# Running the two directions of a chunked delta rule in step instead of two steps apart

### Which function is being tuned?

```
def gated_delta_chunked(q, k, v, beta, g):            # chunks of 64 rows, 8 heads of 64
    ...
    a_kk = jnp.where(strict, jnp.einsum("bhnid,bhnjd->bhnij", k_beta, k) * decay, 0.0)
    t_inv = lax.linalg.triangular_solve(eye + a_kk, eye, left_side=True, lower=True, unit_diagonal=True)
    u = jnp.einsum("bhnij,bhnjd->bhnid", t_inv, v * beta[..., None])
    w = jnp.einsum("bhnij,bhnjd->bhnid", t_inv, k_beta * jnp.exp(gcum)[..., None])
    qk = jnp.einsum("bhnid,bhnjd->bhnij", q, k) * decay
    ...
    def step(state, inp):
        qd, kd, ui, wi, qki, gt = inp
        v_new = ui - jnp.einsum("bhcd,bhde->bhce", wi, state)
        o = jnp.einsum("bhcd,bhde->bhce", qd, state) + jnp.einsum("bhcj,bhje->bhce", qki, v_new)
        state = state * gt[..., None, None] + jnp.einsum("bhcd,bhce->bhde", kd, v_new)
        return state, o
    _, o = lax.scan(step, state0, xs)

def bidir_gated_deltanet(q, k, v, beta, g):
    fwd = gated_delta_chunked(q, k, v, beta[:, :, 0], g[:, :, 0])
    flip = lambda t: jnp.flip(t, axis=1)
    bwd = flip(gated_delta_chunked(flip(q), flip(k), flip(v), flip(beta[:, :, 1]), flip(g[:, :, 1])))
    return fwd + bwd
```

### Which lines change?

The two directions of `units` run in the same steps: the delay of two steps is taken away on every engine, so that each call of `units` has 34 steps in place of 36. The two banks with the products of keys and queries (`kq`), which both directions read, go back to the rotation as soon as they are written, in place of five steps later in the second direction. In the first `chain` the plugs stand at steps 2, 3, 6, 7, 10, 11, 14, 15 in place of 0, 1, 4, 5, 8, 9, 12, 13.

```diff
-        units = lambda g: abreast(self.units(l, g, 0), delayed(self.units(l, g, 1), 2))
+        units = lambda g: abreast(self.units(l, g, 0), self.units(l, g, 1))
         fill = itertools.chain(attention(), project(1, (0, 1)))
         beside(abreast(scalars, begun, delayed(project(0, (1,)), 0)), fill, 1, 1)
         beside(plugged(units(0), plug, (0, 1, 4, 5, 21, 22)), fill, 1, 1)
-        beside(plugged(self.chain(l, 0), plug, (0, 1, 4, 5, 8, 9, 12, 13)), fill, 1, 1)
+        beside(plugged(self.chain(l, 0), plug, (2, 3, 6, 7, 10, 11, 14, 15)), fill, 1, 1)
...
             last.then_inc(*self.up("pe_unit", both, "kq"))
+            for e in range(2):
+                self.give((both, "kq", e), *[("vec_unit", (l, g, jp, s), "q", e) for s in range(2)])
         yield
         yield
         ps = self.take((key, "AT"))
...
         yield
-        if r == 1:
-            for e in range(2):
-                self.give((both, "kq", e), *[("vec_unit", (l, g, jp, s), "q", e) for s in range(2)])
         yield
...
-                together(self.units(l, g, 0), delayed(self.units(l, g, 1), 2))
+                together(self.units(l, g, 0), self.units(l, g, 1))
                 self.chain(l, g)
```

### Where does the old version spend its time?

How to read it: one execution, slowest core, us unless ns; L and a number is a source line. 1 busy time by engine, 2 the same in 40 slices (tenths; PEclk the granted TensorE clock), 3 DMA queues, 4 the chain that set the end, 5 groups by cost and what they waited for, 6 DMA issues and landing times.

```text
span 3266.6 us, 59920 instructions
## 1 busy us (share of the span) xinstructions
PE 3134.2 (96%) x25776; PEld 2480.1 (76%) x25776; DVE 1881.7 (58%) x3058; ACT 1410.9 (43%) x2478; POOL 426.6 (13%) x428
## 2 busy tenths in 40 slices
PE   8899999999999999999999999999999989999999
PEld 5687778888876777878888876767788767676887
DVE  6576657756467676657745665554444655535443
ACT  5645324433246544234423355554433455444432
POOL 0051430000000332500000001121200001203010
PEclk9999999999999999999999999999999999999999
DMA  5001104333332001123333242212132232121223
GB/s 176 28 22 47 41 28 129 100 97 97 97 117 76 21 29 60 36 76 113 97 97 97 87 130 84 88 40 72 58 91 77 89 105 88 46 71 59 83 76 100
DMA packets 80216, 255.03 MB, mean 78 GB/s; under 512 B 11344, under 2 KB 13008, under 8 KB 78928
## 3 DMA queue, kind: packets, MB, share of 16 engines
q1 hardware_dynamic: 79952, 251.19, 24.7%
HBM read 238.08 MB, written 6.29 MB: 75 GB/s over the span
## 4 chain that ended last, share of the span: by engine, by line
PE 77%; DVE 10%; ACT 8%; issue 2%; DMA 2%; POOL 1%; SPq 1%; ACTq 0%; DVEq 0%; POOLq 0%
PE psum L534 74%; PE psum L710 3%; DVE s_wlo L1981 2%; ACT s_tmp L1277 1%; DVE s_xb L1981 1%; ACT s_whi L1277 1%; DVE s_tmp L1984 1%; DMA s_stage<-w 1%; ACT s_E L1277 1%; DVE s_ffy L1984 1%; POOL s_xb L2698 1%; SPq L2832 1%; ACT L1287 1%; DVE psum L1981 0%; ACT L1277 0%
## 5 line engine op out<-in xcount | busy, mean ns | idle before, releaser
L534 PE MATMUL psum<-s_h,s_whi 128*128 128x512 f32 (+1 forms) x4576 | 1453.6, 399 | 14.1 <-DVE s_wlo L1981 6.8
L534 PEld LDWEIGHTS psum<-s_h,s_whi 128*128 128x128 f32 (+1 forms) x4576 | 845.7, 188 | 226.7 <-issue 33.9
L534 PE MATMUL psum<-s_h,s_wlo 128*128 128x512 f32 (+1 forms) x2288 | 895.0, 391 | 0.0
L1981 DVE TENSOR_TENSOR s_wlo<-s_stage,s_whi 128x1024 fp32r<-128x1024 f32 (+2 forms) x468 | 532.5, 1140 | 358.0 <-ACT s_whi L1277 357.2
L1277 ACT ACTIVATE s_whi<-s_stage 128x1024 fp32r<-128x1024 f32 (+2 forms) x468 | 450.0, 966 | 279.9 <-DMA s_stage<-w 80.4
L534 PEld LDWEIGHTS psum<-s_h,s_wlo 128*128 128x128 f32 (+1 forms) x2288 | 430.0, 188 | 94.7
L534 PE MATMUL psum<-s_ffa,s_whi 128*128 128x512 f32 x704 | 217.5, 390 | 4.6 <-DVE s_ffa L1981 4.6
L2698 POOL TENSOR_TENSOR s_xb<-s_xb,s_cstm 64x512 f32<-64x512 f32 x64 | 101.0, 1577 | 897.6 <-DVE s_xb L1981 893.4
L2730 POOL TENSOR_SCALAR s_E<-s_E,s_inv,s_g 128x128 f32<-128x128 f32 (+3 forms) x128 | 77.0, 612 | 1058.2 <-DVE s_inv L2089 1043.5
L1984 DVE SCALAR_TENSOR_TENSOR s_ffy<-psum,s_pcol,s_ffy 128x511 f32<-128x511 f32 x176 | 131.7, 748 | 110.8 <-ACT s_ffy L1277 107.7
L1277 ACT ACTIVATE s_E<-psum,s_nm 128x256 f32<-128x256 f32 (+3 forms) x224 | 114.6, 516 | 174.8 <-DVE s_nm L2067 139.5
(11 more groups left out here) (307 smaller groups left out, 4365.5 us busy)
## 6 DMA issues: line engine op xcount, KB each, us to landing
s_stage<-w SPq DMA_DIRECT2D x192, 512.0 KB, 3.7
s_stage<-wup SPq DMA_DIRECT2D x88, 512.0 KB, 3.6
s_stage<-wo SPq DMA_DIRECT2D x32, 512.0 KB, 3.6
s_stage<-wdn SPq DMA_DIRECT2D x32, 512.0 KB, 3.6
s_stage<-wdn SPq DMA_DIRECT2D x16, 384.0 KB, 3.1
spill<-s_x SPq DMA_DIRECT2D x2, 2048.0 KB, 8.9
s_stage<-woa SPq DMA_DIRECT2D x16, 256.0 KB, 2.6
s_x<-spill SPq DMA_DIRECT2D x2, 2048.0 KB, 7.9
```

The source lines that it names most:

```text
L534: return self.e.matmul(out, left, right, start=first, stop=last, skip_group_check=True)
L1981: return self.e.tensor_tensor(out, a, b, op)
```

### How fast was the old version?

| | |
|---|---|
| time, median of 3 runs | 3271.62 us (3268.41 to 3275.04) |
| the profiled execution | 3268.41 us, span 3266.6 us |
| TensorE busy | 3134.2 us (96%) |
| VectorE busy | 1881.7 us (58%) |
| ScalarE busy | 1410.9 us (43%) |
| GpSimd busy | 426.6 us (13%) |
| granted TensorE clock, mean | 0.997 |
| chain of waits: TensorE, VectorE, ScalarE | 77%, 10%, 8% of the span |

### What was predicted before the run?

TensorE was taken to bound the chunk stages, so the change could only add to or take from its 38 us idle there. About -8 us gained plus 4 us lost gave -4 us: 3268 us, range 3254 to 3284.

### Did it help?

The kernel now needs 1.1% more time.

The changed kernel takes 3303.3 us (3300.07 to 3306.69) against 3270.54 us before, medians of four runs each: it is 33 us slower, where 3268 us was forecast. Over all its 21 runs (3300.07 to 3310.82 us, median 3306.69) the ratio is 1.0108, 95% interval 1.0096 to 1.012, which is 35 us.

A forecast was written before the change was run, and what follows sets the result against it.

The forecast's parts named there:

- The doubled preparation is nearly covered: Joint preparation: GpSimd's masks, back to back from 347.4 to near 362 us, nearly hidden by TensorE's work up to 358.8 us.
- The gain of 1 us in each of eight preparations: Inversion rounds of both directions start together, so waits such as 1.38 us for VectorE may shrink; about -8 us.
- The loss of 0.5 us at each end of the units: At eight unit ends six banks are filled at once, then four more asked for; about +4 us.
- that of nothing to 1 us for the moved plugs and filling steps: Two fill steps per call move from units to chain, and plugs shift; counted as nothing or 1 us.
- The other side that the prediction named: Key-query banks return too early, stopping TensorE 1.5 to 2 us in eight preparations: 3284 us; slower by over 0.2%: 0.23.

### Why was the prediction wrong?

The forecast was 3268 us, no difference to speak of; the kernel took 3303.3 us, 33 us more than the 3270.5 us before.

**The main cause** is the preparation of both directions at once. With the directions two steps apart one direction's masks and VectorE work run under the other's matmul rounds; in step both directions ask for them at the same moment, and TensorE has nothing else in its order. The two stages of the change, one in each layer, became 28.2 us longer (708.1 to 736.3 us): TensorE's idle time went from 38.2 to 58.0 us, and its matmuls took 8.4 us longer. Its waits for VectorE's working tiles of the preparation went from 10.7 to 33.2 us. With one full mask on GpSimd in place of each pair of half masks (which leaves out the crossing of the halves) the kernel took 20.9 us less in step (3303.3 to 3282.4 us) but only 6.7 us less with the directions apart (3272.3 to 3265.6 us), so that some 14 us of the loss (13 to 18 us by the ratios) are GpSimd's queue. With the keys' multiplications two rounds later in VectorE's order it took 10 us less (3293.0 us). The two overlap: with both, and the decayed queries later too, it took 3279.4 us, only 3 us below the masks alone (5 us by the ratios to the kernel before).

**"The doubled preparation is nearly covered"** is the step that failed. The prediction put GpSimd's masks back to back, 15 us from the first to the last, and set them against TensorE's filling work. Their length was right: they ran from 358.9 to 374.4 us. Their start was not. It was taken from the kernel with the directions apart, where the first mask begins 6.4 us after the first decay matmul (340.98 and 347.40 us). In step VectorE does both directions' decay operations first, and it began 9.1 us after (349.84 and 358.90 us). The mask that the second direction's first product needs ended 21.5 us after that matmul (371.38 us), where the prediction's 359 us is 18.0 us after it, and TensorE came to that product at 369.85 us. The prediction also followed only GpSimd's output and not the engine between it and TensorE. VectorE runs its instructions in order. The first subtraction of the second direction stood behind one that waited for GpSimd, the subtractions for the second round behind two multiplications of 1.75 us, and TensorE waited 2.22 and 1.97 us where it had waited 0.39 and 1.38 us before. With the multiplications moved away the second of these waits was gone. With the subtractions reordered as well the kernel took 3293.4 us: nothing more came back, because GpSimd's own mask then ended the first wait. The two queues are nearly equally long, and only the lighter masks shortened it.

**VectorE's durations had no term**, and in the new order they grew where it mattered. In step VectorE's identity subtractions went from a median of 0.99 to 1.75 us and the keys' multiplications from 1.28 to 1.76 us, because they now ran beside GpSimd; instructions with an input in PSUM stayed at 0.68 us, and the decay operations, now ahead of all masks, went from 1.22 down to 0.68 us. The Trainium skill states on the page "SBUF — State Buffer", section "Who interferes with whom", that a VectorE instruction with two inputs in SBUF contends with a GpSimd instruction that reads SBUF, and that one with at most one input in SBUF, outside the 2-port modes, does not. The trace agrees in which instructions are hit, up to 1.78 us, and which are not, at most 0.69 us.

**The gain of 1 us in each of eight preparations**, from rounds that start together, did not come; the waits that were to shrink grew. **The loss of 0.5 us at each end of the units**, and that of nothing to 1 us for the moved plugs and filling steps, are not seen as waits of that kind: in the first layer TensorE was idle 3.15 us before and 2.94 us after in the second half's chain, and 3.1 and 4.2 us in the first half's. No run moved the plugs alone.

**The other side that the prediction named**, banks that come round before VectorE has read them, at 3284 us, had the direction right, and its mechanism is there but small: in one of the four preparations of a layer the transposition waited 1.4 us for the key-query bank. With these banks given back as late as before that wait was gone, and the kernel in step took 3304.4 us, no less than the 3303.3 us.

**The granted clock** was no term of the sum, which let the change add or take idle time alone. In the changed kernel's first layer the clock fell behind each of four waits of 2.06 to 3.28 us (it was 0.50, the level of 1.2 GHz, in 372 to 374 and in 420 to 422 us) and behind none that was shorter, while before it stood at 1.00 in both stages. It does not fall behind every such wait: with the keys' multiplications later and the subtractions reordered, it stayed at 1.00 behind a wait of 2.07 us. The same matmuls took 8.4 us longer in the two stages. With useless matmuls put into the waits, some 2 to 4 us of these 8 came back, at the price of a longer kernel (3314.7 us).

**What stays open.** With lighter masks, later keys and the decayed queries out of the way, the kernel in step (3279.4 us) is still 12.5 us slower than the one apart with the same alterations (3266.9 us). Its trace shows waits of 2.4, 2.1, 1.2 and 1.0 us in each layer for VectorE, ahead of the masks, about 6.7 us a layer, where the one apart has 0.7 and 0.5 us in the first layer. By the order of the program and the traces, the 2.4 and the 1.0 us are banks that VectorE has not read yet, the prediction's other side, and the 2.1 and 1.2 us are VectorE's queue, one step ahead of the masks. This was read from the traces: no run gave the banks back late in this kernel, and none put the plugs back.

### What carries over to other kernels?

Two chains that share helpers are worth keeping out of phase: count, for the moment when both ask, the queue of every engine on the way, and not only of the slowest one, and from the time when the work can start in the new order. In such a queue look for work that nothing needs yet, ahead of what the busiest engine waits for; here two misplaced multiplications cost 10 of 33 us. When a queue is shortened, look at the waits again: a bank turn of 1.4 us that cost nothing here was 2.4 us once the masks were lighter and a multiplication stood ahead of the reading. Before adding up durations, check by form which of them would run beside GpSimd in the new order, and take those at the longer time.

### What did the runs show of the hardware that was not expected?

VectorE's 128x512 f32 elementwise instructions on two tensors took 0.68 us alone and up to 1.78 us beside GpSimd where both inputs were in SBUF, and at most 0.69 us in the same stretches where one was in PSUM. GpSimd's half masks of 64 partitions cost as much as full ones of 128 partitions, 1.285 against 1.298 us at the median of the changed kernel and 1.258 against 1.263 us at the least, so that halving the partitions saved nothing:

```profile
L2697 POOL TENSOR_TENSOR s_tmp<-s_xb,s_cstm x80: 1263/1298/2287, 167.0 to 1411.3; 128x512 f32<-128x512 f32 x80
L2697 POOL TENSOR_TENSOR s_xb<-s_xb,s_cstm x64: 1258/1285/2184, 161.6 to 1391.0; 64x512 f32<-64x512 f32 x64
```

The Trainium skill, "GPSIMD Engine Reference", section "8. Key points", puts VectorE at about twice GpSimd's speed for elementwise work; the trace agrees with 1.29 against 0.68 us.

The granted clock shows in stretches of 10 us of the changed kernel (columns: us, TensorE, weight loads, VectorE, ScalarE, GpSimd, clock, DMA share, GB/s). Each has a wait of TensorE of more than 2 us in it or just ahead, ending at 251.79 (3.28 us), 372.07 (2.22 us) and 419.47 us (2.06 us):

```profile
250.00:260.00 10.00, 8.21 (x204) 7.57 (x204) 9.89 (x15) 2.66 (x4) 3.04 (x3) 0.83 0.01 2
370.00:380.00 10.00, 6.00 (x166) 5.48 (x167) 7.50 (x8) 2.52 (x4) 9.40 (x6) 0.83 0.14 51
420.00:430.00 10.00, 10.00 (x90) 8.70 (x87) 4.24 (x6) 2.14 (x3) 9.53 (x7) 0.85 0.01 2
```

A group of 64 small matmuls took 3.63 us at 419.47, right after such a wait, and 2.08 us at 229.26, at the full 2.4 GHz. In the change with the keys' multiplications later and the subtractions reordered, the same group took 2.08 us at 415.18, after a wait of 2.07 us.
